# Seven-product chunks at both ends of a dense layer, and GpSimd summing one chunk's weights

### Which function is being tuned?

```python
def swiglu(h, wg, wu, wd):
    return (jax.nn.silu(h @ wg) * (h @ wu)) @ wd
...
    for i in range(DEPTH_2):
        mod = cs @ ada_w[i] + ada_b[i]
        sh1, sc1, g1, sh2, sc2, g2 = [m[:, None, :] for m in jnp.split(mod, N_MOD, axis=-1)]
        ...
        x = x + g1 * mix
        h = rms_norm(x, norm_ffn_g[i]) * (1 + sc2) + sh2
        x = x + g2 * swiglu(h, ffn_w_gate[i], ffn_w_up[i], ffn_w_down[i])
```

### Which lines change?

The last chunk of both layers and the first of the second layer take seven products. The hidden values of chunk 10 are turned between the parts of chunk 9's down product. The sums of the weights of the second layer's chunk 0 are made by GpSimd, behind the bias it adds to X; for layer two the parity of the `wsum` buffer is swapped. TensorE waits for all of the right half of HT ahead of that chunk's first product, for the left half ahead of the second, and for `hsum` ahead of the third. The semaphore counts are numbered by name.

```diff
-    def weights_summed(f, e):
-        return f * (1 + 7 * NSEV) + (1 if e == 1 else 1 + 7 * (e - 2) + 2)
...
-    CHUNKS_7 = range(1, LAST_E)
-    PE_MARKS = marks([(f, e, what) for f in range(2) for e in range(1, FFN_CHUNKS)
-                      for what in ((("turn", 0), ("turn", 1)) if e > 1 else ()) + (("P6", "P4") if e < LAST_E else ())])
-    ACT_MARKS = marks([(f, e, what) for f in range(2) for e in range(FFN_CHUNKS)
-                       for what in (("gate", 0),) + ((("move", 0), ("move", 1)) if e > 1 else ()) +
-                       ((("gate", 1),) if 0 < e < LAST_E else ())])
+    CHUNKS_7 = (range(1, FFN_CHUNKS), range(0, FFN_CHUNKS))
+    PE_MARKS = marks([(f, e, what) for f in range(2) for e in (*CHUNKS_7[f], FFN_CHUNKS)
+                      for what in ((("turn", 0), ("turn", 1)) if e - 1 in CHUNKS_7[f] else ()) +
+                      (("P6", "P4") if e < FFN_CHUNKS else ())])
+    ACT_MARKS = marks([(f, e, what) for f in range(2) for e in range(FFN_CHUNKS + 1)
+                       for what in ((("gate", 0),) if e < FFN_CHUNKS else ()) +
+                       ((("move", 0), ("move", 1)) if e - 1 in CHUNKS_7[f] else ()) +
+                       ((("gate", 1),) if e < FFN_CHUNKS and e in CHUNKS_7[f] else ())])
+    SUM_MARKS = marks([(f, e, what) for f in range(2) for e in (-1, *CHUNKS_7[f])
+                       for what in ((("W", 1) if f == 0 else "X",) if e < 0 else
+                                    ("U1",) + ((("W", e + 1),) if e < LAST_E else ()) + ("U2", "U5", "U3", "U7", "U6"))])
+
+    def row_sum(f, e, what):
+        return SUM_MARKS[f, e, what]
+
+    def weights_summed(f, e):
+        return SUM_MARKS[f, -1 if e == 1 and f == 0 else e - 1, ("W", e)]
+
+    def wsum_of(f, e):
+        return wsum[:, (e + f) % 2]
...
+            def down_part(n, par, f, first=False, part=None):
                 w = w_slot(n, D)
-                for i, h in pieces():
+                for i, h in part or pieces():
...
-            def seven(f, e):
-                n_g, n_u, n_d = chunk(f, "g", e), chunk(f, "u", e), chunk(f, "d", e - 1)
+            def seven(f, e, norm):
+                n_g, n_u = chunk(f, "g", e), chunk(f, "u", e)
                 gate, up = w_slot(n_g), w_slot(n_u)
                 half = lambda ap, h: [ap[:, 4 * h + k, :] for k in range(4)]
                 rows = lambda h, i: [HT[:, 4 * h + k, i * P:(i + 1) * P] for k in range(4)]
                 hs7 = lambda j: [hsum[:, j, k, :] for k in range(4)]
-                ws7 = lambda j: [wsum[:, e % 2, j, k, :] for k in range(4)]
+                ws7 = lambda j: [wsum_of(f, e)[:, j, k, :] for k in range(4)]
+                former = e - 1 in CHUNKS_7[f]
+                inner = 0 < e < LAST_E
                 arrive(pe, n_g)
                 arrive(pe, n_u)
-                pe.wait_ge(combined, weights_summed(f, e))
-                if e > 1:
-                    pe.wait_ge(combined, row_sum(f, e - 1, 2))
+                if e:
+                    pe.wait_ge(combined, weights_summed(f, e))
+                else:
+                    pe.wait_ge(biased_x, TT + 1)
+                    pe.wait_ge(right, 4 * (norm + 1))
+                if former:
+                    pe.wait_ge(combined, row_sum(f, e - 1, "U2"))
                 product(P2, rows(1, 0), half(gate, 1))
+                if e == 0:
+                    pe.wait_ge(left, 4 * (norm + 1))
                 product(P1, rows(0, 0), half(gate, 0)).then_inc(used, 1)
-                if e > 1:
-                    pe.wait_ge(combined, row_sum(f, e - 1, 5))
+                if e == 0:
+                    pe.wait_ge(combined, row_sum(f, -1, "X"))
+                if former:
+                    pe.wait_ge(combined, row_sum(f, e - 1, "U7"))
                 product(P5, hs7(0), ws7(0))
-                if e > 1:
+                if former:
                     turn_hid(f, e - 1, 0)
                 product(P3, hs7(3), half(up, 1))
-                if e > 1:
+                if former:
                     turn_hid(f, e - 1, 1)
-                    pe.wait_ge(combined, row_sum(f, e - 1, 6))
-                else:
+                    pe.wait_ge(combined, row_sum(f, e - 1, "U6"))
+                elif e:
                     wait_hid(f, 0, 0)
                 product(P6, hs7(1), ws7(1)).then_inc(sevens, 1)
-                arrive(pe, n_d)
-                wait_hid(f, e - 1, 0)
-                if f == 0 and e == 1:
-                    pe.wait_ge(moved, M_VECTORS)
-                down_part(n_d, (e - 1) % 2, 0, e == 1)
-                wait_hid(f, e - 1, 1)
+                if inner:
+                    n_d = chunk(f, "d", e - 1)
+                    arrive(pe, n_d)
+                    wait_hid(f, e - 1, 0)
+                    if f == 0 and e == 1:
+                        pe.wait_ge(moved, M_VECTORS)
+                    down_part(n_d, (e - 1) % 2, 0, e == 1)
+                if e:
+                    wait_hid(f, e - 1, 1)
                 product(P7, hs7(2), half(up, 0)).then_inc(used, 1)
-                down_part(n_d, (e - 1) % 2, 1, e == 1).then_inc(used, 1)
-                pe.wait_ge(combined, row_sum(f, e, 2))
+                if inner:
+                    down_part(n_d, (e - 1) % 2, 1, e == 1).then_inc(used, 1)
+                pe.wait_ge(combined, row_sum(f, e, "U2"))
                 product(P4, rows(1, 1), ws7(2)).then_inc(sevens, 1)
 
             def ffn(f, norm, early=None, late=None):
-                for kind, b in (("g", 2), ("u", 3)):
-                    n = chunk(f, kind, 0)
-                    arrive(pe, n)
-                    if kind == "g":
-                        first_rows(n, b, 0, norm)
-                    else:
-                        half_rows(n, PS[:, b, 0:S], 0)
-                    half_rows(n, PS[:, b, S:2 * S], 1).then_inc(used, 1)
+                if f == 0:
+                    for kind, b in (("g", 2), ("u", 3)):
+                        n = chunk(f, kind, 0)
+                        arrive(pe, n)
+                        if kind == "g":
+                            first_rows(n, b, 0, norm)
+                        else:
+                            half_rows(n, PS[:, b, 0:S], 0)
+                        half_rows(n, PS[:, b, S:2 * S], 1).then_inc(used, 1)
                 if early is not None:
                     early()
-                for e in CHUNKS_7:
-                    seven(f, e)
-                gate, up = chunk(f, "g", LAST_E), chunk(f, "u", LAST_E)
-                arrive(pe, gate)
-                pe.wait_ge(combined, row_sum(f, LAST_E - 1, 5))
-                half_rows(gate, PS[:, 0, 0:S], 0)
-                half_rows(gate, PS[:, 0, S:2 * S], 1).then_inc(used, 1)
-                turn_hid(f, LAST_E - 1, 0)
-                arrive(pe, up)
-                half_rows(up, PS[:, 1, 0:S], 0)
-                turn_hid(f, LAST_E - 1, 1)
-                half_rows(up, PS[:, 1, S:2 * S], 1).then_inc(used, 1)
-                n = chunk(f, "d", LAST_E - 1)
+                for e in CHUNKS_7[f]:
+                    seven(f, e, norm)
+                n, par = chunk(f, "d", LAST_E - 1), (LAST_E - 1) % 2
                 arrive(pe, n)
-                wait_hid(f, LAST_E - 1, 1)
-                down_part(n, (LAST_E - 1) % 2, 0)
-                down_part(n, (LAST_E - 1) % 2, 1).then_inc(used, 1)
+                down_part(n, par, 0)
+                turn_hid(f, LAST_E, 0)
+                down_part(n, par, 1, part=pieces()[:2])
+                turn_hid(f, LAST_E, 1)
+                down_part(n, par, 1, part=pieces()[2:]).then_inc(used, 1)
+                wait_hid(f, LAST_E, 1)
                 if late is not None:
-                    pe.wait_ge(combined, row_sum(f, LAST_E - 1, 6))
+                    pe.wait_ge(combined, row_sum(f, LAST_E, "U6"))
                     late()
                 arrive(pe, chunk(f, "d", LAST_E))
-                pe.wait_ge(hid_ready, FFN_CHUNKS * (f + 1))
                 last_down(f, chunk(f, "d", LAST_E), LAST_E % 2)
...
-                whole_silu(0, 2)
-                for e in CHUNKS_7:
-                    act.wait_ge(combined, row_sum(f, e, 0))
+                if f == 0:
+                    whole_silu(0, 2)
+                for e in CHUNKS_7[f]:
+                    act.wait_ge(combined, row_sum(f, e, "U1"))
                     act.activation(gate_act[:, e % 2, 0], gate_pre[:, 0], ACT.Silu).then_inc(silu_ready, 1)
-                    if e > 1:
+                    if e - 1 in CHUNKS_7[f]:
                         move_hid(e - 1)
-                    act.wait_ge(combined, row_sum(f, e, 6))
+                    act.wait_ge(combined, row_sum(f, e, "U6"))
                     act.activation(gate_act[:, e % 2, 1], gate_pre[:, 1], ACT.Silu).then_inc(silu_ready, 1)
-                whole_silu(LAST_E, 0)
-                move_hid(LAST_E - 1)
+                move_hid(LAST_E)
...
-                step(dve.tensor_tensor(hsum[:, 3], a12, hsum[:, 1], ALU.subtract))
```

(62 more changed lines are left out.)

### What did one profiled run look like?

How to read it: one execution, slowest core, us unless ns; L and a number is a source line. 1 busy time by engine, 2 the same in 40 slices (tenths; PEclk the granted TensorE clock), 3 DMA queues, 4 the chain that set the end, 5 groups by cost and what they waited for, 6 DMA issues and landing times. The chain is left out here.

```text
span 1510.6 us, 18736 instructions
## 1 busy us (share of the span) xinstructions
PE 1414.7 (94%) x7507; PEld 1053.9 (70%) x7507; DVE 792.9 (52%) x1392; ACT 270.9 (18%) x597; POOL 225.0 (15%) x305
## 2 busy tenths in 40 slices
PE   6999998977677999999999999999999999999997
PEld 1877646534344888778888888777776887777775
DVE  3488767322214676844542013888726983544432
ACT  3121211100002112313353101000012262100001
POOL 5082010000002000543345103000001000000000
PEclk9999999999889999999999999999999999999999
DMA  9986668999999688747764445888753403444440
GB/s 346 322 282 244 231 262 357 384 415 417 418 417 321 200 292 292 267 124 186 165 154 132 147 142 199 327 323 322 275 184 125 139 30 107 144 157 158 162 138 28
DMA packets 173062, 352.48 MB, mean 233 GB/s; under 512 B 6921, under 2 KB 134080, under 8 KB 155568
## 3 DMA queue, kind: packets, MB, share of 16 engines
q1 hardware_dynamic: 163840, 310.73, 57.6%
q0 software_dynamic: 9136, 40.55, 9.1%
HBM read 350.09 MB, written 1.16 MB: 233 GB/s over the span
## 5 line engine op out<-in xcount | busy, mean ns | idle before, releaser
L1769 PE MATMUL PS<-HT,ring 128*128 128x256 f32 x1152 | 260.0, 384 | 0.1
L1769 PEld LDWEIGHTS PS<-HT,ring 128*128 128x128 f32 x1152 | 217.2, 191 | 36.6 <-issue 8.5
L2562 PE MATMUL PS<-ring,hid 128*128 128x512 f32 x320 | 143.6, 593 | 0.0
L2562 PEld LDWEIGHTS PS<-ring,hid 128*128 128x128 f32 x320 | 61.0, 191 | 60.2 <-issue 58.2
L2556 PE MATMUL PS<-HT,ring 128*128 128x256 f32 x464 | 101.6, 379 | 0.0
L2556 PEld LDWEIGHTS PS<-HT,ring 128*128 128x128 f32 x464 | 88.0, 190 | 11.6
L1944 PE MATMUL PS<-ring,y_T 128*128 128x256 f32 x384 | 83.3, 380 | 0.0
L1257 PE MATMUL PS<-ring_extra,slot_rows 128*32 128x256 f32 x592 | 56.2, 443 | 28.0 <-DMA ring_extra<-in_expert_w_gate 18.3
L1944 PEld LDWEIGHTS PS<-ring,y_T 128*128 128x128 f32 x384 | 73.1, 191 | 9.7
L1524 DVE TENSOR_TENSOR X<-X,PS 128x1024 f32<-128x1024 f32 x14 | 17.1, 1221 | 117.5 <-PE PS L1308 117.5
L2585 PE MATMUL PS<-ada_stage,tap_diag 128*128 128x256 f32 x288 | 68.1, 380 | 0.0
(11 more groups left out here) (589 smaller groups left out, 2175.5 us busy)
## 6 DMA issues: line engine op xcount, KB each, us to landing
ring<-in_hy_w_in SPq DMA_DIRECT2D x40, 1024.0 KB, 7.5
ring_extra<-in_w_ada SPq DMA_DIRECT2D x24, 1024.0 KB, 8.9
ada_stage<-in_ada_w POOLq DMA_DIRECT2D x24, 1024.0 KB, 7.5
ring<-in_ffn_w_gate SPq DMA_DIRECT2D x22, 1024.0 KB, 5.7
ring<-in_ffn_w_up SPq DMA_DIRECT2D x22, 1024.0 KB, 5.7
ring<-in_ffn_w_down SPq DMA_DIRECT2D x22, 1024.0 KB, 5.7
ring_extra<-in_expert_w_gate SPq DMA_DIRECT2D x20, 1024.0 KB, 18.9
ring_extra<-in_expert_w_down SPq DMA_DIRECT2D x18, 1024.0 KB, 25.7
```

The costliest lines, as they stand in the source:

```text
L1769: mm = pe.matmul(dst, w[:, k, half * P:(half + 1) * P], HT[:, k, :], start=(k == 0), stop=(k == KT - 1))
L2562: mm = pe.matmul(PS[:, 4 + 2 * i + h, :], hid[:, par, f, i * P:(i + 1) * P], w[:, f, h * 512:(h + 1) * 512], start=first and f == 0, stop= ...
```

### What were the times without the change?

| what | value |
|---|---|
| median of three runs | 1514.64 us |
| the profiled execution | 1512.3 us |
| its span in the trace | 1510.6 us |
| TensorE busy, mean granted clock | 1414.7 us (94%), 0.98 |
| VectorE, ScalarE, GpSimd busy | 792.9, 270.9, 225.0 us |
| matmuls of the seven-product chunks (L2585), 128x256 | mean 380 ns |
| tap operations on VectorE (L3051), 128x256, x159 | 476 ns, idle before 0.0 us |
| dense weights, issue to landing | 5.7 us |

### What was predicted before the run?

TensorE was taken to bound both dense layers. The chunks' -2.1 us and 7.0 us from GpSimd's weight sums holding up VectorE gave +4.9 us, or 1519.5 us, range 1511.8 to 1524.

### Faster or slower?

Run time went up by 0.51%.

The kernel took 1524.19 us with the change (median of 11 runs, 1521.02 to 1529.47) and 1515.56 us before it (11 runs, 1511.84 to 1522.94). The ratio is 1.0051, with a 95% interval of 1.0038 to 1.0063: 7.7 us slower by the ratio, between 5.8 and 9.5 (the two medians lie 8.6 us apart). The span of the profiled execution grew from 1510.6 to 1520.8 us.

What follows compares the result with a forecast made beforehand.

Steps and rivals of the forecast that it cites:

- GpSimd's sums hold VectorE up one for one: Tap chain: four sums of 2.35 us hold VectorE back about 2.1 us each, 8.3 in all; 7 reach the end.
- that half clock: TensorE's idle stretch of 7 us may lower its granted clock and cost more; no size given.
- that the taps themselves would be held: Tap chain: taps read two SBUF tensors each, so were taken to be held by GpSimd's sums as well.
- The rival, that back-to-back operations keep GpSimd out: Tap chain: GpSimd finishes late but before 1287, only savings remain, 1512.5 us; no chance of its own, faster given 0.17.
- that the two last chunks would save 1.3 us each in full: Last chunk of each layer: eight products become seven, plus two turns; 1.30 us saved each, 2.6 us together.
- the first chunk of layer two saves nothing: Start of layer two: P2 waits for HT's right pieces; with turns and row sum 0.5 us lost.

### Why the kernel became slower, and where the prediction was right or wrong

**The main cause: four sums on GpSimd made VectorE's tap chain late, and that chain ends the convolution.** GpSimd's sums of the weights of layer two's first chunk began when their second block had landed, at 1215.30 us, amid the chain of taps in which VectorE has no gap. Two tensor_tensor and three tensor_scalar operations took 9.9 us in place of 1.9; TensorE waited 6.71 us for the last tap tile, and the subtraction of the mean behind it came 7.5 us later, counted from TensorE's first tap. With the sums alone put into the kernel before, it took 1.0062 times as long (1.004 to 1.0084), with the same 7.5 us at the same place. With the sums moved behind the layer norm and all else as changed, the 7.5 us were gone from the trace and the ratio fell from 1.0051 to 1.0016.

**Right in size: GpSimd's sums hold VectorE up one for one.** The forecast was 8.3 us of lateness on VectorE, 1.2 us of slack and 7 us at the end; measured were 8.1 us, 1.2 and 6.9, and 0.5 to 0.6 more from the half clock that TensorE's idle stretch brought. The forecast had named that half clock, without a price.

**Wrong: that the taps themselves would be held.** The forecast assumed it of them as operations with two inputs in SBUF. The run of taps beside the first sum kept its pace (11 in 4.43 us, as before) and held up GpSimd. Held were the operations between two runs of taps: two tensor_tensor and three tensor_scalar. That the sum came out right is in part luck, as the four sums found four places to get in there. For tensor_tensor the assumption holds (0.42 us became 2.47), and it is GpSimd's reading that does it: beside memsets of about the same length they kept 0.42 us, while the tensor_scalar operations were held even then (5.04 us for two). The Trainium skill, page "SBUF — State Buffer", section "Who interferes with whom", says of a VectorE instruction with two SBUF inputs that it contends with a GpSimd instruction that reads SBUF, not with one that only writes it; the trace agrees for tensor_tensor, by 2.47 and 0.42 us. By the same section tensor_scalar can enter a mode that takes both pairs of ports; its 5.04 us beside memsets agree.

**The rival, that back-to-back operations keep GpSimd out, was true for 2.3 us only.** GpSimd's first sum took 4.55 us, not 2.35: it got its turn when the row of overlapping tap operations ended. From there, among operations that do not overlap, the two engines alternated.

**Wrong: that the two last chunks would save 1.3 us each in full.** Layer two's did. Layer one's lost 1.15 us. The forecast took 2.0 us from the end of the product P4 to finished hidden values, from inner chunks, where VectorE has worked off its other operations by then. Layer one's additions are now spread over ten chunks, and two of them, 2.35 us each, stood in the last chunk ahead of U6, VectorE's last sum. In an inner chunk both halves of a down product stand between the last products and give VectorE time; in the last chunk they do not. So U6 began 4.4 us after P4's end, the hidden values came late and TensorE waited 2.22 us. With the additions ended one chunk earlier U6 began 0.2 us after P4's end, the wait was gone and the chunk saved 1.28 us.

**Right: the first chunk of layer two saves nothing.** Forecast was 0.5 us lost. At full clock it was 0.6 us (16.15 us in place of 16.00, and 0.43 for the turns), since the one product saved (1.7 us) is what the wait for the right half of HT costs (its first product began 1.8 us later).

**Left open by the forecast, and by the runs: the clock at the start of layer two.** The transposes ahead of it took 3.46 us after the change and 2.03 before; of the eight traces five show a granted clock of 0.56 to 0.69 there, with that chunk whole (the sums or the memsets alone) and with it converted. Filler that kept the clock at the taps did not prevent it. What sets it was not found. It added 1.2 to 2.2 us in the traces that show it with the chunk converted, as much as the effects of the chunks that it hides in the times.

Together, 7.5 us at the taps, 1.15 in layer one, 0.6 for the first chunk and 1.3 saved make 7.95 us, or 9.1 with the 1.2 us of the slow start that the trace of the change shows; 7.7 were measured (5.8 to 9.5). The forecast of 4.9 us more lies below that. What it lacked is the last chunk of layer one, 1.3 us saved on paper and 1.15 lost, and the 0.5 us of half clock at the taps.

### What carries over to other kernels?

Work given to an idle GpSimd is free only while VectorE is not on the critical path beside it: here each of GpSimd's four sums added about its own length of 2 us to a chain of tensor_tensor and tensor_scalar operations that do not overlap. The same four sums cost 7.5 us in one place and nothing at the convolution's end when they began 39 us later, so look first at what VectorE does when the data lands. When a chunk at the end of a pipeline takes on the form of the inner ones, check each filler operation that the missing neighbour used to hide.

### What did the runs show of the hardware?

- A memset on GpSimd does not hold a tensor_tensor of VectorE (0.42 us) and does hold a tensor_scalar (two in 5.04 us, 0.61 alone). Four memsets of 2760 columns took 9.82 us; 9.4 us is the estimate from one of 6144 columns in 5.24 us.
- A run of overlapping scalar_tensor_tensor operations (11 in 4.43 us, before and after) was not slowed by GpSimd's waiting sum. It kept that sum waiting to its own end (4.55 us in place of 2.35).
- After 6.7 us without a matmul the granted clock was 0.50 for the next 2 us; two records took 1.22 us, and 0.70 with filler in the wait. After an idle stretch of 4.2 us two records took 1.22 us as well. Busy time by stretch of the kernel after (us, then each engine's busy time, PEclk the granted clock):

```profile
core 0: us, PE busy (x) PEld busy (x) DVE busy (x) ACT busy (x) POOL busy (x), PEclk, DMA share, GB/s
1243.20:1249.80 6.60, 0.00 (x0) 0.00 (x0) 6.45 (x16) 0.00 (x0) 0.00 (x0) 0.72 0.00 0
1249.80:1252.00 2.20, 2.14 (x4) 1.44 (x5) 0.88 (x1) 0.00 (x0) 0.00 (x0) 0.50 0.00 0
...
1293.40:1297.00 3.60, 3.46 (x16) 3.06 (x16) 1.99 (x4) 0.50 (x2) 0.00 (x0) 0.56 0.25 83
```

  0.50 is the lower of the clock's two levels, 1.2 GHz.
